# Modulation sums of a two-layer hybrid decoder: six accumulators, first sums on TensorE, reordered transfers and GpSimd steps

## The diff under test

- In layer 0 blocks 0 to 3 are summed as strips on TensorE (`first_rows`: four column-tiled strips of 32 partitions, two halves accumulated), copied out by ScalarE and then folded. VectorE's four sums there are gone. The norm of `x` runs before these blocks' vectors are there, `x` is loaded ahead, and the first `w_in` slot is loaded in two halves.
- Blocks 4 to 9 get six accumulators instead of two that take turns; VectorE alternates one sum and one shift (sum 4, shift 0, ... sum 9, shift 5), and the folds come after `rf5`. Sum 10 stands before the queries' rotation and sum 11 before the key norm.
- SyncE loads block 0 of the next layer between the two `w_out` slots, and slot 4 of `w_in` one block later. The strips and fold of the next layer's block 1 move into the mixed steps.
- GpSimd makes the compress blocks after the second query tile instead of after the first key tile, and three exponentials of ScalarE stand earlier.

```diff
 def bank_plan(l):
 
-    p = [("vec", "v")] + ([] if l else [(f"mod{j}", "v") for j in range(4)])
-    p += [(f"hT{j}", "av"[j % 2]) for j in range(4)]
-    p += [("rf0", "a"), ("rf1", "a"), ("mod4", "v"), ("rf2", "a"), ("rf3", "a"), ("mod5", "v"),
-          ("rf4", "a"), ("mod6", "v"), ("rf5", "a"), ("mod7", "v"), ("q0", "v"), ("q1", "v"), ("mod8", "v")]
+    turned = [(f"hT{j}", "av"[j % 2]) for j in range(4)]
+    if l:
+        p = [("vec", "w")] + turned
+    else:
+        p = [("fst0", "b"), ("fst1", "b"), ("vec", "w"), ("mod0", "w"), ("mod1", "w"), ("fst2", "b")] + turned
+        p += [("mod2", "w"), ("fst3", "b"), ("mod3", "w")]
+    p += [(f"rf{j}", "a") for j in range(6)]
+    p += [("mod4", "v"), ("mod5", "v"), ("q0", "v"), ("q1", "v"), ("mod6", "v"), ("mod7", "v")]
...
     p += [("lw0", "a"), ("lw1", "a"), ("la0", "a"), ("la1", "a"), ("lg0", "a"), ("lg1", "a"), ("kn", "v"), ("cT", "a"),
-          ("kb0", "v"), ("kb1", "v"), ("k0", "v"), ("mod9", "v"), ("k1", "v"), ("ch", "v"), ("g0", "v"),
+          ("kb0", "v"), ("kb1", "v"), ("k0", "v"), ("mod8", "v"), ("mod9", "v"), ("k1", "v"), ("ch", "v"), ("g0", "v"),
...
-    p += [(f"mk{b}{t}", "v") for t in range(2) for b in range(2)] + rows_of(1) + [("co0", "v"), ("co1", "v")] + fold_of(1)
-    for s in mixed_steps():
+    p += [(f"mk{b}{t}", "v") for t in range(2) for b in range(2)] + [("co0", "v"), ("co1", "v")]
+    for s in mixed_steps(l):
         p += step_banks(s)
...
                 order += [("O", p - 2)]
     assert p == PAIRED - 1
     order = [(k, n) for k, n in order if k not in "STO" or n >= 0]
+    if l < DEPTH - 1:
+        order.insert(order.index(("t", 2)) + 1, ("rows", 1))
+        order.insert(order.index(("t", 4)) + 1, ("fold", 1))
     return order
...
-                for j, slot, user in ((5, 3, "rf1"), (6, None, None), (7, 4, "rf3"), (8, None, None),
+                for j, slot, user in ((5, 3, "rf1"), (6, None, None), (7, None, None), (8, 4, "rf3"),
                                       (9, 5, "rf5"), (10, None, None), (11, 6, "cT")):
                     load_mod(l, j)
                     if slot:
                         filled(sp, l, user)
                         load_in(l, slot)
-                for i, user in ((0, "k1"), (1, "g1")):
-                    filled(sp, l, user)
-                    load_out(l, i)
+                filled(sp, l, "k1")
+                load_out(l, 0)
+                if ahead:
+                    load_mod(l + 1, 0)
+                filled(sp, l, "g1")
+                load_out(l, 1)
                 filled(sp, l, "m1")
                 for c in range(2):
                     load_gate_up(l, 0, 0, c)
                 if ahead:
-                    for j in range(FIRST):
+                    for j in range(1, FIRST):
                         load_mod(l + 1, j)
...
-                if j == 0:
-                    sp.dma_start(xs[:], x[0].rearrange("(t p) d -> p t d", p=P)).then_inc(s_rows, 16)
                 if j == 1:
                     load_vectors(0)
-            load_in(0, 0)
+            for half, sem_ in enumerate((s_first, s_slot[0])):
+                c0 = IN_SLOTS[0][0] + 256 * half
+                sp.dma_start(ring[:, 0, :, 256 * half:256 * half + 256],
+                             w_in[0, :, c0:c0 + 256].rearrange("(k p) n -> p k n", p=P)).then_inc(sem_, 16)
...
+                def vectors():
+
+                    pe.wait_ge(s_small, (l + 1) * 16 * SMALL)
+                    transposes(l, "vec", [(0, vec_rows[:])])
+
+                def first_rows(j):
+
+                    b = fill(l, f"fst{j}")
+                    if j == 0:
+                        pe.wait_ge(s_setup["vector"], SET_SILU)
+                        hold()
+                    for h in range(2):
+                        if j % 2:
+                            w = ring[:, 2, 4 * h:4 * h + 4]
+                            pe.wait_ge(s_modx[h], (j // 2 + 1) * 16)
+                            pe.sem_inc(s_modl[h], 16)
+                        else:
+                            w = modw[:, h]
+                            pe.wait_ge(s_modl[h], (j + 1) * 16)
+                        for k in range(4):
+                            last = mm(b[32 * k:32 * k + 32, :], cwide[:, 4 * h + k, :], w[:, k, :], start=h == 0, stop=h == 1)
+                        if h == 0:
+                            last.then_inc(s_modu[0], 1)
+                    done(f"fst{j}", last)
...
                     b = fill(l, f"mod{j}")
-                    pe.wait_ge(s_acc, sums_before(l, j) + 1)
+                    if j < FIRST:
+                        emptied(l, f"fst{j}")
+                    else:
+                        pe.wait_ge(s_acc, sums_before(l, j) + 1)
...
-                if not l:
-                    for j in range(FIRST):
-                        mod(j)
-                to_T("hT", 1)
+                if l:
+                    vectors()
+                    to_T("hT", 1)
+                else:
+                    first_rows(0), first_rows(1)
+                    vectors()
+                    mod(0), mod(1)
+                    first_rows(2)
+                    to_T("hT", 1)
+                    mod(2)
+                    first_rows(3)
+                    mod(3)
                 emptied(l, "hT2")
...
                 def rf(j):
                     b = fill(l, f"rf{j}")
-                    if j % 2 == 0:
+                    if j == 0 and not l:
+                        pe.wait_ge(s_first, 16)
+                    elif j % 2 == 0 or j == 1 and not l:
                         slot(j // 2, 1)
...
-                rf(0), rf(1), mod(4), rf(2), rf(3), mod(5), rf(4), mod(6), rf(5), mod(7)
+                rf(0), rf(1), rf(2), rf(3), rf(4), rf(5)
+                mod(4), mod(5)
                 slot(0, 2)
                 tok("q0", 0, 0, 384, 0), tok("q1", 0, 0, 384, 1)
-                mod(8)
+                mod(6), mod(7)
...
                 tok("k0", 1, 128, 384, 0)
-                mod(9)
+                mod(8), mod(9)
                 tok("k1", 1, 128, 384, 1)
...
+                if not l:
+                    for j in range(FIRST):
+                        b = filled(act, l, f"fst{j}")
+                        act.sem_inc(s_modu[1], 1)
+                        A(acc_of[j], b[:], ACT.Copy).then_inc(s_drain["b"], 1)
...
                         if (name, t) == ("q", 1):
                             pool.wait_ge(s_kn, l + 1)
                             g.tensor_tensor(knr, knr, mhalf[:].to_broadcast([P, 12]), ALU.pow).then_inc(s_kni, 1)
-                        if (name, t) == ("k", 0):
                             compress_blocks()
...
             def mod_sum(chain, l, j):
 
                 o = acc_of[j]
-                if j >= FIRST + 2 or (j >= FIRST and not l):
-                    filled(dve, l, f"mod{j - 2}")
+                if j >= FIRST + 6:
+                    filled(dve, l, f"mod{j - 6}")
                 for h in range(2):
-                    if j < FIRST and j % 2:
-                        w = ring[:, 2, 4 * h:4 * h + 4]
-                        dve.wait_ge(s_modx[h], (j // 2 + 1) * 16)
-                        dve.sem_inc(s_modl[h], 16)
-                    else:
-                        w = modw[:, h]
-                        dve.wait_ge(s_modl[h], (l * MODJ + j + 1) * 16)
+                    w = modw[:, h]
+                    dve.wait_ge(s_modl[h], (l * MODJ + j + 1) * 16)
...
-            for j in range(FIRST):
-                mod_sum(su, 0, j)
...
-                mod_sum(d, l, 4), shift(0), shift(1), mod_sum(d, l, 5), mod_out(4), shift(2), shift(3)
-                mod_sum(d, l, 6), mod_out(5), shift(4), mod_sum(d, l, 7), mod_out(6), shift(5)
+                for j in range(6):
+                    mod_sum(d, l, FIRST + j), shift(j)
...
-                mod_sum(d, l, 8), mod_out(7)
+                mod_out(4), mod_out(5)
+                mod_sum(d, l, 10)
                 rope_q(0)
-                mod_sum(d, l, 9)
                 rope_q(1)
-                mod_out(8)
+                mod_out(6), mod_out(7)
+                mod_sum(d, l, 11)
                 b = take("kn")
                 ts(knr, b[:, 0:12], 1e-24, None, ALU.max).then_inc(s_kn, 1)
...
-                mod_sum(d, l, 10)
...
-                mod_sum(d, l, 11)
```

More of the change, by code:

```diff
@@ L96, in bank_plan, with mixed_steps @@
     return p
-def mixed_steps():
+def mixed_steps(l):
     order = []
@@ L129, in step_banks @@
     kind, n = step
+    if kind == "rows":
+        return [(f"str{n}", "a")]
+    if kind == "fold":
+        return [(f"fold{n}", "v")]
     if kind == "x":
@@ L308, in trunk @@
         after_hi = big[:].rearrange("p a i t -> p (a i t)")[:, 4096:5120]
-        acc_of = [acc[:, 0], acc[:, 1], after_hi[:, 0:512], after_hi[:, 512:1024]] + [acc[:, j % 2] for j in range(FIRST, MODJ)]
+        acc_of = [acc[:, 0], acc[:, 1], after_hi[:, 0:512], after_hi[:, 512:1024]] + [acc[:, 0], acc[:, 1]]
```

(64 more changed lines are left out.)

71 lines of the change are left out of this document (22 added, 49 removed).

## The computation

```python
c_act = jax.nn.silu(c)
for l in range(DEPTH):                       # DEPTH 2, SEQ 256, D_MODEL 1024
    mod = (c_act @ w_mod[l] + b_mod[l])[:, None, :]          # w_mod[l] is 1024 x 6144, f32
    sh1, sc1, g1, sh2, sc2, g2 = jnp.split(mod, 6, axis=-1)
    h = rms_norm(x, norm_mix[l]) * (1 + sc1) + sh1
    proj = h @ w_in[l]
    ...
    prev = jnp.pad(feat, ((0, 0), (1, 0), (0, 0)))[:, :-1]   # the RWKV part: feat = rfeat
    feat = feat + (prev - feat) * mu
    r, k, v, wd, ad, gd = split_cols(feat, (RWKV_WIDTH,) * 3 + (DECAY_LORA, AAA_LORA, GATE_LORA))
    decay = jnp.exp(-DECAY_SCALE * jax.nn.sigmoid((w0 + jnp.tanh(wd) @ w_up).astype(jnp.float32)))
    ...
    kk = kk / jnp.maximum(jnp.sqrt(jnp.sum(kk * kk, axis=-1, keepdims=True)), 1e-12)
    ...                                       # NSA and MoBA attention, RWKV-7 recurrence, w_out,
    ...                                       # then a second modulated norm and a 16-expert top-2 MoE
```

## Where the time went without the edit

| | |
|---|---|
| median of 3 runs | 980.88 us (975.23 to 987.36) |
| the profiled execution | 980.65 us, span 978.9 us, mean granted clock 0.925 |
| TensorE matmul busy | 828.3 us (85%) |
| VectorE busy | 674.7 us (69%) |
| ScalarE, GpSimd busy | 377.2 us (39%), 59.8 us (6%) |
| moved by DMA | 197.75 MB, mean 202 GB/s |
| operations of the modulation sums on VectorE (L1622) | 119 records, 89.7 us, mean 754 ns |

### Profiler output for the unedited kernel

How to read it: one execution, slowest core, us unless ns; L and a number is a source line. 1 busy time by engine, 2 the same in 40 slices (tenths; PEclk the granted TensorE clock), 3 DMA queues, 4 the chain that set the end, 5 groups by cost and what they waited for, 6 DMA issues and landing times. The chain is left out here.

```text
span 978.9 us, 15653 instructions
## 1 busy us (share of the span) xinstructions
PE 828.3 (85%) x5863; PEld 627.9 (64%) x5863; DVE 674.7 (69%) x1304; ACT 377.2 (39%) x662; POOL 59.8 (6%) x70
## 2 busy tenths in 40 slices
PE   0498889679989789999996988898997868999994
PEld 0486556358874467787775856557985347777873
DVE  6757686146627579999946586835654678999983
ACT  2001111125512357777722002004442247777751
POOL 0000131021000000000000001303000000000000
PEclk9999898989959789999997998899997959999997
DMA  8997845360001719999977486722000215999961
GB/s 312 374 323 275 320 160 204 116 231 3 2 30 58 258 58 313 356 362 360 318 253 219 172 309 210 258 87 88 3 2 1 97 75 174 357 360 361 364 214 44
DMA packets 134105, 197.75 MB, mean 202 GB/s; under 512 B 14224, under 2 KB 85634, under 8 KB 134018
## 3 DMA queue, kind: packets, MB, share of 16 engines
q1 hardware_dynamic: 132866, 195.50, 57.7%
q10 hardware_dynamic: 1152, 1.05, 0.5%
HBM read 194.44 MB, written 1.05 MB: 200 GB/s over the span
## 5 line engine op out<-in xcount | busy, mean ns | idle before, releaser
L2012 DVE TENSOR_TENSOR gate_up_low<-weight_ring,gate_up_high 128x1024 fp32r<-128x1024 f32 x128 | 150.3, 1219 | 11.3 <-ACT gate_up_high L1398 11.3
L1398 ACT ACTIVATE gate_up_high<-weight_ring 128x1024 fp32r<-128x1024 f32 x128 | 131.2, 1056 | 55.8 <-DMA weight_ring<-in_moe_w_up_dram 42.5
L1107 PE MATMUL bank<-gate_up_high,slot_T_high 128*128 128x512 f32 x256 | 103.8, 406 | 2.2 <-DVE gate_up_low L2012 1.3
L743 PE MATMUL bank<-activations_T,weight_ring 128*128 128x256 f32 x416 | 100.7, 405 | 2.5 <-DVE activations_T L1701 2.5
L1108 PE MATMUL bank<-gate_up_low,slot_T_high 128*128 128x512 f32 x256 | 101.0, 395 | 0.0
L1109 PE MATMUL bank<-gate_up_high,slot_T_low 128*128 128x512 f32 x256 | 100.9, 394 | 0.0
L760 PE MATMUL bank<-weight_ring,activations_T 128*128 128x384 f32 (+2 forms) x256 | 100.1, 548 | 0.0
L743 PEld LDWEIGHTS bank<-activations_T,weight_ring 128*128 128x128 f32 x416 | 84.9, 206 | 17.9 <-issue 5.2
L1622 DVE SCALAR_TENSOR_TENSOR modulation_acc<-modulation_ring,silu_c,modulation_acc 128x512 f32<-128x512 f32 x119 | 89.7, 754 | 6.0 <-DMA modulation_ring<-in_w_mod_dram 1.7
L760 PEld LDWEIGHTS bank<-weight_ring,activations_T 128*128 128x128 f32 x256 | 51.1, 203 | 42.3 <-issue 20.8
L2012 DVE TENSOR_TENSOR down_low<-weight_ring,down_high 128x1024 fp32r<-128x1024 f32 x64 | 75.6, 1223 | 0.0
(11 more groups left out here) (318 smaller groups left out, 1311.6 us busy)
## 6 DMA issues: line engine op xcount, KB each, us to landing
modulation_ring<-in_w_mod_dram SPq DMA_DIRECT2D x44, 1024.0 KB, 6.6
weight_ring<-in_moe_w_gate_dram SPq DMA_DIRECT2D x64, 512.0 KB, 4.7
weight_ring<-in_moe_w_up_dram SPq DMA_DIRECT2D x64, 512.0 KB, 6.0
weight_ring<-in_moe_w_down_dram SPq DMA_DIRECT2D x32, 1024.0 KB, 6.1
weight_ring<-in_w_in_dram SPq DMA_DIRECT2D x10, 2048.0 KB, 10.1
weight_ring<-in_w_out_dram SPq DMA_DIRECT2D x4, 2048.0 KB, 11.2
weight_ring<-in_w_mod_dram SPq DMA_DIRECT2D x4, 1024.0 KB, 12.2
weight_ring<-in_w_in_dram SPq DMA_DIRECT2D x2, 1608.0 KB, 9.2
```

The costliest lines, as they stand in the source:

```text
L743: last = mm(b[:, at:at + SEQ], ring[:, r, k, c0:c0 + P], actT[:, k, :], start=k == 0, stop=k == KD - 1)
L1107: mm(out_, a_hi, b_hi, start=start, stop=False)
L1398: A(parts(gu_hi[j], 4 * c)[part], parts(ring[:, j], 4 * c)[part], ACT.Copy).then_inc(s_guhi[c], 1)
L2012: tt(lo, w, hi.bitcast(F32), ALU.subtract).then_inc(lo_sem, 1)
```

## Timing with the edit

Run time stayed within half a per cent, down by 0.46%.

The changed kernel takes 976.28 us (median of 20 runs, 970.36 to 980.53) against 982.60 us for the kernel before (20 runs, 975.23 to 987.36). The ratio is 0.9954, with a 95% interval of 0.9932 to 0.9976: faster by half a per cent, clear of noise and well within 2%, where 966 us (1.5% less than before) was forecast.

What follows compares the result with a forecast made beforehand. Before the first projection the kernel was taken as bound by VectorE's modulation sums and by transfers at 367 GB/s. Layer 0's removed waits of 4.2 and 11.1 us, layer 1 at zero, gave 980.9 - 15 = 966 us, range 954 to 976.

Steps and rivals of the forecast that it cites:

- The cause of the gain: Layer 0, TensorE: the 11.1 us wait for the next layer's first modulation block goes, its load now before the second output slot.
- strongest rival: Both layers: sums ahead of shift 5 and the norm step hold TensorE 10 us longer each; 985 us, no own chance given.
- LoRA at 107 to 108: Layer 0: LoRA products, needing shift 5 behind sums up to block 9, start at 107 to 108 us instead of 110.1.
- 36 MB at 367 GB/s: Layer 0 loads: about 36 MB must land before shift 5, taking 99 us at 367 GB/s.
- roughly cancel the 4.5 us wait there: Layer 0, norm step: sums 10 and 11 ahead of it roughly cancel its 4.5 us wait and use up the 2 us LoRA gain.
- The 4.2 us wait for the compress blocks: Layer 0, TensorE: this 4.2 us wait is saved because GpSimd makes the compress blocks earlier.
- TensorE is dense behind them, so the end moves by them: After layer 0's removed waits, together about 15 us: TensorE has dense work, so the kernel's end moves by that amount.
- 37 was forecast: Layer 0: strips on TensorE let the first projection start near 37 us, about 12 us earlier than 48.95.
- Layer 1: Net zero: waits for sums (0.5 and 3.6 us) and compress blocks go, but block 9's sum waits for queued loads.

## Afterwards

### Why the prediction was wrong

The forecast was 966 us, and 976.28 us were measured, just outside the range of 954 to 976; the gain was 0.5%, not 1.5%. The missing 10 us went, in the main, into sums of modulation blocks that the change put ahead of the last time shift and of the key norm on VectorE: with the four of them that stand last put back, and all else as changed, the kernel took 965.56 us.

**The cause of the gain was named rightly.** In the kernel before, TensorE waited 11.1 us in layer 0 for the next layer's first modulation block, whose load stood behind the first expert weights. With nothing but this load moved ahead (and the second block's strips moved back) the kernel took 968.35 us instead of 980.98 (ratio 0.9879). With this one move undone in the changed kernel it took 994.87 us. Without it the change is a loss, so everything that it gains hangs on it.

**What the rest brings was wrong in sign.** The forecast let the remaining parts of the change come out 4 us ahead, by the removed wait for compress blocks. Without the early load they cost 13.9 us (994.87 against 980.98), and on top of it 7.9 us (976.28 against 968.35). The compress blocks are not what costs: made early on top of the early load alone, with nothing else of the change, they gave 965.33 us, which is the forecast 966. The cost lies in the late places of the last shift and the key norm on VectorE, behind sums whose weights have not landed. With the sums of blocks 8 to 11 put back to their old places, and all else as changed, the kernel took 965.56 us (964.66 to 966.13), 10.7 us less. That is the number that says where the expected gain went. The forecast named as its strongest rival that the sums ahead of the last shift and of the norm step hold TensorE 10 us longer in each layer, which makes 985 us; that mechanism came true, at about half its size.

**The step that failed, term by term.**

- "LoRA at 107 to 108" us: they started at 113.11. The sum took 36 MB at 367 GB/s, the rate of two windows of the kernel before (20 to 40 and 60 to 80 us). The window between them carried 318 GB/s and the one from 80 to 100 us 258. In the changed kernel 34.8 MB had been moved by 105.39 us, a mean of 330 GB/s, and 36 MB at this rate take 109 us, not 99 (an estimate). So the bytes were about right and their rate was not. Block 9's sum started at 105.39 us only, after a 3.1 us wait, and ended at 111.4. In the code each half of a block's weights is loaded only when the buffer's last sum is over, and then queues behind a weight slot. The term was 5 to 6 us too small.
- Sums 10 and 11 "roughly cancel the 4.5 us wait there": the key norm's input was taken at 130.93 us instead of 120.91, 10 us later. Later stages gave part of it back, as the two sums no longer stood there and the compress blocks were ready sooner, so that the compress products came 2.8 us later. With only these two sums put back, the kernel took 969.40 us (964.51 to 972.92), which the noise does not separate from the whole change.
- The 4.2 us wait for the compress blocks, counted as gone: 1.4 us of it stayed in each layer.
- The clock was left out. TensorE's 19.6 us wait in layer 0 and its 9.2 us wait in layer 1, both ahead of the LoRA products, are followed by work at a lowered clock: granted 0.50 from 100 to 120 us, where the kernel before had 0.93, and 0.50 from 575 to 585 us. How long this lasted differed between two executions of the same kernel (0.84 and 0.65 from 120 to 140 us). With a second lowered stretch of the slower one (0.83 against 1.00 from 160 to 180 us) it made 7 us by the strips of the next layer. The Trainium skill, "TensorE: Matmul & The Clock Gate", in the section "HAM oscillation — how this bites in real kernels", describes waits that send the engine back to half rate so that the next work starts cold; the traces agree, with 0.50 behind the 19.6 us.

**"TensorE is dense behind them, so the end moves by them" held only until 650 us, and only in one of two traces.** In the first, the changed kernel led by 15.0 us at layer 0's chunk products and by 15.9 us at layer 1's, which is what was forecast; in the second it led by 8.0 and 8.2 us there. That the first one meets the forecast is in part luck. At the compress products it was 2.8 us behind and not 4 ahead. Of the 17.7 us that it gained from there to the chunk products, the removed wait makes 11.7 (with a second piece of 0.6). The other 6 us are in the main the same products at a higher clock: granted 1.00 from 140 to 200 us, where the kernel before had 0.82 to 0.91. From there on the same thing was lost in both traces. At the second norm of layer 1 the first led by 8.5 us, and both kernels had run the same instructions in between. The recurrent stage, from layer 1's chunk products to the first product with the state, took 75.8 us where it had taken 70.1, and again 75.3 in a second trace, with a granted clock of 0.83 in its first 20 us instead of 1.00. Between the compress products and that stretch the changed kernel has no wait of TensorE over 1.0 us. Within it stands a wait of 1.8 us in the middle of eight like products (1.6 us in the second trace), which the kernel before does not have. In the 5 us in which it begins the clock is 1.00, and in the 5 us in which it ends 0.60. All four traces with the long stage have this wait and none of the four with the short one. What brings the wait is open.

**What was right on the start.** The projection began at 38.86 us (37 was forecast, 48.95 before), and nothing of these 10 us was left at the LoRA products. Block 5's sum started at 66.82 us and before at 67.44, though the projection had begun 10 us earlier: its weights were not there sooner, and the DMA share from 20 to 80 us is 0.97 to 1.13. A kernel without the first sums on TensorE and with two accumulators, but with the early load and the early compress blocks, took 965.33 us; one with both, and the late sums put back, took 965.56. So at the end the earlier start and the six accumulators show no gain. Whether they have one is open: the second of these kernels led the first by 6.5 us at layer 1's chunk products (640.87 against 647.35 us) and lost it in the stages behind, 5.5 us of it in the stage with the lowered clock.

**Layer 1** came out at zero up to its chunk products in the first trace (the lead was 16.0 us at its start and 15.9 there), as forecast; in the second it lost 3.2 us by then (11.4 and 8.2). Both lost about 8 us from there to the end, which was not forecast.

### What to carry to other kernels

When work is put ahead of a chain's next link because "the engine is free", look when its data land: with six sums between the shifts that others wait for, TensorE waited 19.6 us; with the last two of them behind the shifts, it waited 3.2 us there, and the kernel (with two later sums moved as well) was 10.7 us faster. Take a change of many parts apart before it is kept: here one moved load alone gave 12.6 us, and the whole gave 6.3. In these traces a wait opened on TensorE cost more than its length, as the work behind it ran at half clock for a while (0.50 behind the 19.6 us); count that when waits are moved rather than removed.

### What was not expected of the hardware

- The same matmuls at 0.50 and 1.00: the compress products' stage, 64 matmuls, took 3.62 us in the kernel before, behind a wait of 4.2 us, and 2.06 us in the changed one, behind a wait of 1.4 us.
- A stretch with TensorE busy for 16 to 17 of 20 us and no long wait ahead was granted 0.83 in three traces (two of the changed kernel) and 0.91 in a fourth, and 1.00 in the four others. The first four have a wait of 1.6 to 1.8 us inside a group of like products, and the clock is lowered from there.
- Two executions of one kernel, alike to 0.3 us at 125 us, stood 7 us apart at 190 us, with the same waits of TensorE in between and another granted clock.
